# A hybrid encoder step with a routed expert layer: expert tokens moved by indirect transfers instead of selection products

### Which function is being tuned?

```python
def _moe(h, router, wg, wu, wd):
    logits = jnp.einsum('bld,de->ble', h, router).astype(jnp.float32)
    top_v, top_i = lax.top_k(logits, TOP_K)
    gates = jax.nn.softmax(top_v, axis=-1)
    dense_gate = jnp.sum(jax.nn.one_hot(top_i, N_EXPERTS, dtype=jnp.float32) * gates[..., None], axis=-2)
    out = jnp.zeros_like(h)
    for e in range(N_EXPERTS):
        out = out + dense_gate[..., e:e + 1].astype(h.dtype) * _swiglu(h, wg[e], wu[e], wd[e])
    return out
...
        x = x + g2 * f
```

### What does the change do?

The token rows of `hT` are not split any more. ScalarE copies them to `h_tok` and GpSimd stores them to device memory (`h_rows`). For each block, three small products sum, for each slot, its gate and three row numbers (in `h_rows`, in the prompt output, in the sample output); an empty slot gets a number out of bounds, which the transfers leave out. GpSimd fetches the rows of a block by an indirect transfer into `gtok`. The rows of `x` (24 transposes) and `g2` (16 transposes) are turned into token form before the routing, and the rows of `x` are stored to the outputs at once. A finished block's rows are scaled by the slot's gate (ScalarE), multiplied by `g2` of either group (VectorE, pairs 2 and 3 of the next block) and added to the output rows by two indirect transfers with addition. Gather, scatter, `acc`, the transposed selection, the addition to `xT` and the transposes, copies and stores at the end are gone. Cut to its core:

```diff
@@ TensorE, ahead of the wait for h2_ready
+                if l == DEPTH - 1:
+                    for g, (t0, n) in enumerate(TB):
+                        for f in range(2):
+                            o = use(("xt", g, f))
+                            for k in range(4):
+                                last = nc.tensor.transpose(o[0:n, 128 * k:128 * k + 128], xT[...], ident)
+                            full(last, ("xt", g, f))
+                    for g in range(2):
+                        for f in range(2):
+                            o = use(("g2", g, f))
...
                 pe.wait_ge(sem("h2_ready"), l + 1)
@@ TensorE, blocks
-            def scatter(i, some=range(KD)):
...
             def slots(i):
                 pe.wait_ge(sem("pick_ready"), nth(i, 1, 1))
+                pe.wait_ge(sem("slot_cols_ready"), 1)
                 for g, (t0, n) in enumerate(TB):
-                    nc.tensor.transpose(banks[6][:, t0:t0 + n], pick[0:n, g, :].bitcast(F32), ident[0:n, 0:n])
-                for g, (t0, n) in enumerate(TB):
-                    last = mm(banks[7][:, 0:1], pick[0:n, g, :].bitcast(F32), gatei[0:n, g, bass.ds(nth(i, 1), 1)],
+                    last = mm(banks[6][:, 0:4], pick[0:n, g, :], slot_cols[0:n, g, bass.ds(nth(i, 1), 1), :],
                               start=g == 0, stop=g == 2)
...
-            def gather(i, half):
...
             def turn_tokens(i, half):
-                pe.wait_ge(sem("gtok_ready"), nth(i, 2, half + 1))
+                pe.wait_ge(sem("tokens_fetched"), nth(i, 16, 16))
...
                         if p == 1 and not first:
-                            pe.wait_ge(sem("y_split"), nth(i, 2))
+                            pe.wait_ge(sem("y_read"), nth(i, 2))
...
-                    if 2 <= p < 6 and not first:
-                        scatter(after(i, -1), range(2 * p - 4, 2 * p - 2))
-                    if p == 7:
-                        slots(i)
-                    if p in (9, 10) and more:
-                        gather(after(i, 1), p - 9)
+                    if p == 6 and more:
+                        slots(after(i, 1))
                     if p in (11, 12) and more:
                         turn_tokens(after(i, 1), p - 11)
@@ ScalarE: one copy at a time, each waited for
+            def token_rows(name, dst):
+                for g, (t0, n) in enumerate(TB):
+                    for f in range(2):
+                        take(act, (name, g, f))
+                        done(A(dst[0:n, g, 512 * f:512 * f + 512], ps((name, g, f))[0:n, :], ACT.Copy), (name, g, f))
+                        await_done(act, (name, g, f))
+                    act.sem_inc(sem(name + "_copied"), 1)
...
-            def round_y(i):
+            def gate_rows(i):
                 act.wait_ge(sem("u_used"), nth(i, UNITS, UNITS + 3))
-                act.wait_ge(sem("slots_ready"), nth(i, 2, 2))
+                act.wait_ge(sem("slot_set"), nth(i, 1, 1))
                 for u in range(2):
...
+                    A(y_tok[:, 512 * u:512 * u + 512], banks[4 + u][:, :], ACT.Copy, scale=slot_gate[:, 0:1]
+                      ).then_inc(sem("y_read"), 1)
@@ VectorE
-                    done(v.tensor_tensor(ht_lo[0:n, g, part], ps(("ht", g, f))[0:n, :], ht_hi[0:n, g, part].bitcast(F32),
-                                         ALU.subtract), ("ht", g, f))
...
+            link(v.tensor_tensor(o4, oh4, gate.unsqueeze(2).to_broadcast(full4), ALU.mult))
+            v.tensor_copy(slot_cols[:, :, :, 1:4], ...)
+            v.tensor_reduce(slot_cols[:, :, :, 0], o4, AX.X, ALU.add).then_inc(sem("slot_cols_ready"), 1)
...
-            def y_rest(i):
-            def add_scattered(i, some=range(KD)):
-            def gated_to_x(k, src):
+            def slot_rows(i):
+                dve.wait_ge(sem("slots_summed"), nth(i, 1, 1))
+                v.tensor_scalar(row_from[:, :], banks[6][:, 1:2], float(FAR), None, ALU.add)
+                v.tensor_copy(slot_next[:, 0:1], banks[6][:, 0:1])
+                v.tensor_scalar(slot_next[:, 1:3], banks[6][:, 2:4], float(FAR), None, ALU.add
+                                ).then_inc(sem("slot_rows_ready"), 1)
+            def set_slots(i):
+                if not (isinstance(i, int) and i == 0):
+                    dve.wait_ge(sem("rows_added"), nth(i, 32))
+                dve.wait_ge(sem("slot_rows_ready"), nth(i, 1, 1))
+                v.tensor_copy(row_to[:, :], slot_next[:, 1:3])
+                v.tensor_copy(slot_gate[:, :], slot_next[:, 0:1]).then_inc(sem("slot_set"), 1)
+            def gate_features(i, g):
+                if g == 0:
+                    dve.wait_ge(sem("slot_set"), nth(i, 1, 1))
                 for u in range(2):
+                    dve.wait_ge(sem("y_read"), nth(i, 2, u + 1))
                     part = slice(512 * u, 512 * u + 512)
+                    v.tensor_tensor(y_add[:, g, part], y_tok[:, part], g2row[:, g, part], ALU.mult
+                                    ).then_inc(sem("rows_gated"), 1)
...
+                    if p in (2, 3) and not first:
+                        gate_features(after(i, -1), p - 2)
+                    if p == 5:
+                        if more:
+                            choose(after(i, 1))
+                        if not first:
+                            set_slots(i)
+                    if p == 7 and more:
+                        slot_rows(after(i, 1))
@@ GpSimd
+            for g, (t0, n) in enumerate(TB):
+                pool.wait_ge(sem("ht_copied"), g + 1)
+                pool.dma_start(h_rows[t0:t0 + n, :], h_tok[0:n, g]).then_inc(sem("h_stored"), 16)
+            for g, (t0, n) in enumerate(TB):
...
+                pool.dma_start(out[r0:r0 + n, :], x_rows[0:n, g]).then_inc(sem("x_stored"), 16)
+            def fetch_tokens(i):
+                pool.wait_ge(sem("slot_rows_ready"), nth(i, 1, 1))
...
+                pool.indirect_dma_start(gtok[:, :], None, h_rows, bass.IndirectOffsetOnAxis(row_from[:, 0:1], 0),
+                                        bounds_check=T - 1, oob_is_err=False).then_inc(sem("tokens_fetched"), 16)
+            def add_rows(i):
+                for g, last in ((0, SEQ - 1), (1, DEC - 1)):
+                    pool.wait_ge(sem("rows_gated"), nth(i, 4, 2 * g + 2))
+                    pool.sem_inc(sem("add_begun"), 1)
+                    pool.indirect_dma_start(y_out[g], bass.IndirectOffsetOnAxis(row_to[:, g:g + 1], 0), y_add[:, g], None,
+                                            bounds_check=last, oob_is_err=False, compute_op=ALU.add
+                                            ).then_inc(sem("rows_added"), 16)
+                pool.wait_ge(sem("rows_added"), nth(i, 32, 32))
...
+            fetch_tokens(0)
+            pool.wait_ge(sem("x_stored"), 48)
+            fetch_tokens(1)
+            with pool.Fori(0, middle) as i:
+                add_rows((i, 0))
+                fetch_tokens((i, 2))
+            add_rows((middle, 0))
+            add_rows((middle, 1))
```

More of the change, by code:

```diff
@@ L43 @@
 ITEMS = 12
+FAR = 1024
 GRP = ((0, 0, SEQ), (1, SEQ, DEC))
@@ L258, in psum_plan @@
         else:
+            for g in range(3):
+                for f in range(2):
+                    use(("xt", g, f))
+            for g in range(2):
+                for f in range(2):
+                    use(("g2", g, f))
             use(("logits",))
@@ L1082, in _ @@
             down(final, PAIRS - 1, split_at(0, 2))
-            scatter(final)
-            for f in range(2):
-                pe.wait_ge(sem("y_final"), 4 * f + 4)
-                for g, (t0, n) in enumerate(TB):
-                    o = use(("y", g, f))
-                    for k in range(4):
-                        last = nc.tensor.transpose(o[0:n, 128 * k:128 * k + 128],
-                                                   xT[:, (4 * f + k) * T + t0:(4 * f + k) * T + t0 + n], ident)
-                    full(last, ("y", g, f))
         @block.scalar
@@ L1379, in item @@
                     if p == 1 and not first:
-                        round_y(after(i, -1))
+                        gate_rows(after(i, -1))
                     if p or not first:
@@ L1387, in item @@
                         round_unit(after(i, 1), 0, 0)
-                    if p == 8:
-                        slots(i)
-                    if p in (10, 11) and more:
-                        gather_out(after(i, 1), p - 10)
             act.wait_ge(sem("state_out"), 32 * DEPTH)
@@ L1398, in _ @@
             middle = act.value_load(ids[0:1, ITEMS:ITEMS + 1], min_val=NX - 2, max_val=ITEMS - 2)
-            for half in range(2):
-                gather_out(0, half)
             for b in range(2):
@@ L1412, in _ @@
             round_hidden(final, PAIRS - 1)
-            round_y(final)
-            for g, (t0, n) in enumerate(TB):
-                take(act, ("y", g, 0))
-                A(y_tok[0:n, g, 0:512], ps(("y", g, 0))[0:n, :], ACT.Copy).then_inc(sem("y_left_ready"), 1)
+            gate_rows(final)
         @block.vector
@@ L2051, in item @@
```

(20 more changed lines are left out.)

131 lines of the change are left out of this document (49 added, 82 removed).

### What did one profiled run look like?

One profiled execution on the slowest core, in us unless ns is written; L12 is line 12 of the kernel. 1 busy time (PEld: TensorE's weight loads), 2 busy tenths in 40 slices (PEclk: granted clock), 3 DMA queues, 4 the chain that ended last, 5 costly groups with the idle time before them and its releaser, 6 DMA issues.

```text
span 1841.8 us, 26983 instructions
## 1 busy us (share of the span) xinstructions
PE 1727.2 (94%) x9690; PEld 1431.8 (78%) x9690; DVE 1306.6 (71%) x1561; ACT 1048.2 (57%) x1162; POOL 17.2 (1%) x31
## 2 busy tenths in 40 slices
PE   5898988999989988789999999999999999999996
PEld 2797576999969856667888788788888887887885
DVE  2576355454466735578888888888988988888894
ACT  2362433444345433357777777776767777777672
POOL 0000100000000010000000000000000000000000
PEclk9899998999999999779999999999999999999997
DMA  9562355445445312369999999999999999999981
GB/s 355 209 250 81 140 183 225 161 159 187 165 175 204 120 49 98 137 226 367 327 357 351 330 363 349 334 357 335 356 355 332 352 352 329 355 362 329 363 320 49
DMA packets 107754, 480.97 MB, mean 261 GB/s; under 512 B 7712, under 2 KB 7872, under 8 KB 95264
## 3 DMA queue, kind: packets, MB, share of 16 engines
q1 hardware_dynamic: 106128, 475.69, 70.8%
q0 software_dynamic: 1552, 4.28, 0.7%
HBM read 476.97 MB, written 2.97 MB: 261 GB/s over the span
## 4 chain that ended last, share of the span: by engine, by line
PE 86%; DVE 7%; issue 3%; ACT 2%; DMA 1%; DVEq 0%; SPq 0%; POOL 0%; ACTq 0%; POOLq 0%
PE bank L996 16%; PE bank L976 11%; PE bank L978 10%; PE bank L977 10%; PE bank L594 7%; PE bank L596 7%; PE bank L595 7%; PE bank L630 2%; PE bank L602 1%; PE bank L986 1%; PE bank L744 1%; PE bank L609 1%; PE bank L805 1%; ACT u_hi L1329 1%; PE bank L1033 1%
## 5 line engine op out<-in xcount | busy, mean ns | idle before, releaser
L1997 DVE TENSOR_TENSOR u_lo<-xring,u_hi 128x2048 fp32r<-128x2048 f32 x335 | 763.0, 2289 | 110.9 <-ACT u_hi L1329 106.2
L1329 ACT ACTIVATE u_hi<-xring 128x2048 fp32r<-128x2048 f32 x335 | 640.4, 1914 | 52.8 <-PE bank L996 48.6
L976 PE MATMUL bank<-u_hi,hg_hi 128*128 128x512 f32 x896 | 365.3, 408 | 3.4 <-DVE u_lo L1997 2.8
L978 PE MATMUL bank<-u_hi,hg_lo 128*128 128x512 f32 x896 | 352.2, 393 | 0.0
L977 PE MATMUL bank<-u_lo,hg_hi 128*128 128x512 f32 x896 | 350.8, 392 | 0.0
L976 PEld LDWEIGHTS bank<-u_hi,hg_hi 128*128 128x128 f32 x896 | 168.9, 188 | 42.5 <-issue 9.2
L978 PEld LDWEIGHTS bank<-u_hi,hg_lo 128*128 128x128 f32 x896 | 168.7, 188 | 37.4
L977 PEld LDWEIGHTS bank<-u_lo,hg_hi 128*128 128x128 f32 x896 | 169.4, 189 | 30.4
L594 PE MATMUL bank<-hm_hi,wm_hi 128*128 128x288 f32 x480 | 147.7, 308 | 30.7 <-DVE hm_lo L1459 27.4
L996 PE MATMUL bank<-u_hi,at_hi 128*128 128x512 f32 x448 | 139.5, 393 | 6.7 <-DVE at_lo L2016 6.7
L595 PE MATMUL bank<-hm_hi,wm_lo 128*128 128x288 f32 x480 | 144.2, 300 | 0.0
(11 more groups left out here) (315 smaller groups left out, 2454.6 us busy)
## 6 DMA issues: line engine op xcount, KB each, us to landing
xring<-w_moe SPq DMA_DIRECT2D x336, 1024.0 KB, 5.6
ring<-w_ada SPq DMA_DIRECT2D x32, 1536.0 KB, 6.7
ring<-w_win SPq DMA_DIRECT2D x22, 1024.0 KB, 6.6
ring<-w_up SPq DMA_DIRECT2D x22, 1024.0 KB, 4.9
ring<-w_down SPq DMA_DIRECT2D x8, 1408.0 KB, 6.0
ring<-w_wo SPq DMA_DIRECT2D x8, 1024.0 KB, 4.7
ring<-w_wqb SPq DMA_DIRECT2D x2, 1152.0 KB, 5.8
ring<-w_wkvb SPq DMA_DIRECT2D x2, 1024.0 KB, 4.8
```

What stands on the lines that cost most here:

```text
L976: mm(banks[p % 2][:, :], hg_hi[:, k], w_hi, start=k == 0, stop=False)
L978: last = mm(banks[p % 2][:, :], hg_lo[:, k], w_hi, start=False, stop=k == KD - 1)
L1329: A(u_hi[:, split_at(p, c)], xring[:, r * UNITW:(r + 1) * UNITW], ACT.Copy).then_inc(sem("u_hi_done"), counts)
L1997: v.tensor_tensor(u_lo[:, s], xring[:, r * UNITW:(r + 1) * UNITW], u_hi[:, s].bitcast(F32), ALU.subtract).then_inc(sem("u_lo_done"), counts)
```

### What were the times without the change?

| | us |
|---|---|
| median of 3 runs (1840.73 to 1848.92) | 1842.61 |
| the profiled execution | 1843.64 |
| its span, first to last instruction | 1841.8 |
| TensorE busy | 1727.2 (94%) |
| VectorE busy | 1306.6 (71%) |
| ScalarE busy | 1048.2 (57%) |
| GpSimd busy | 17.2 (1%) |

### Faster or slower?

Run time went down by 2.7%.

The changed kernel takes 1793.93 us in the median (1791.07 to 1799.36), the kernel before 1842.53 beside it on the same chip: a ratio of 0.9734, 95% interval 0.9699 to 0.9768. The forecast was 1787 in a range of 1777 to 1824, faster at 0.83. The profiled execution took 1791.07 us with a span of 1789.3, 52.5 us under the span before.

What follows compares the result with a forecast made beforehand. TensorE was taken to bound the expert blocks. 47.7 us removed from it, less 0.8 before the experts, plus 9.6 at the end, gave 56.5 saved: 1786, written as 1787 us, range 1777 to 1824.

Steps and rivals of the forecast that it cites:

- three kinds of pairs: Pairs in the expert blocks with scatter, gather or slot step, longer than plain ones; savings 16.0, 24.8 and 5.7 us.
- VectorE's lateness: Pairs 2 and 3: two gate products each make VectorE 0.65 us late; 2.1 us lost over seven blocks.
- the saving against it: Pairs 0 and 1: y's remainder, which TensorE awaited, goes; 2.1 us saved, so nothing net.
- No price for the DMA: In the blocks, 1.6 MB of new traffic beside 44.0 MB, 373 to 379 GB/s, was counted as costing nothing.
- The waits of the queue: Fill queue: SP waited 392.9 of 500 us for VectorE to return buffers, so the consumer, not memory, holds the fills.
- the 412 GB/s: Rate of the same transfers just before the experts, six fills queued and nobody holding them; taken as available to the blocks.
- the share of 0.95: DMA engines' reported busy share in a block before the change, at 347 GB/s; rival reading: full share gives only 365.
- The head: Stage before the experts, routing to first turned token: 0.8 us lost; bounds a gain of 1.5 and a loss of 4.
- The end: From the first read of the last y to span end: 21.5 us becomes 11.9, 9.6 saved; bounds 12.1 and 2.1 saved.
- Rivals 1, 2 and 4: DMA bounds (0.12, 1804 to 1818); GpSimd issues hold VectorE (0.14, 1805 to 1835); rows fetched late (0.12 with Rival 3).
- Rival 3: Pair 5: VectorE waits for the previous block's adds, delaying TensorE; 1879 us at 30 us per add; 0.12 with the fourth rival.
- L: Time for the second add's issue, both lists and read-add-write; each block pays what exceeds 16.8 us; at 24.4 the gain is spent.

Runs made afterwards that it cites:

- the second version: Changed kernel with ScalarE's copies of y behind the weight unit, gate products spread over pairs 2 to 5, adds' wait and next slots later: 1786.43 us, ratio 0.9681.

### Why was the prediction right, and where not?

- **The bound and the loop: right.** 47.7 us were forecast, all but 1.25 from the excess of three kinds of pairs over a plain one; 46.9 came. The products put back show that TensorE's time is the block's time, to the hundredth.
- **VectorE's lateness: right; the saving against it: wrong.** I had counted 2.1 us lost for the gates and 2.1 saved at the boundary, where y's remainder goes. Spreading the gates gave 1.8 back, so the first held. The saving did not come: ScalarE's copies of y took the remainder's place ahead of a weight unit, and moving them gave 4.0. The step that failed is "where a stall goes, say what is late next", at a boundary where the operand of the next wait changed engines. It hardly shows in the loop's total, and that is partly luck. A plain pair was 8.41 us before, too (1129.95 to 1138.36 in the earlier trace rows); measured against that and not against 8.42 the pieces that went were worth 0.5 us more than I counted, over 50 pairs. The rest of the difference was not taken apart.
- **No price for the DMA: right, and for the reason given.** The waits of the queue and the 412 GB/s were the better signs than the share of 0.95; with four extra loads 28 of 40 slices stood at 402 to 421 GB/s.
- **The head: the fetch was mis-sized.** Forecast 0.8 lost, with 4 as the bound. The routing ahead of the choice gave 0.7 where 0.5 was counted, but by luck: 1.5 behind the logits, less 0.8 beside the memset of `gtok`, for which the sum had no term. That makes 3.4 lost. Behind the choice I had 8.2 us from the choice to the first turn and 11.0 came. Of the 2.8 the fetch is 1.6 (7.45 from its issue to landing, of which the issue is 2.37; I took 0.87 + 5.0), a hand-over of about 1 us from VectorE's list to GpSimd's issue that had no term at all, and 0.3 for the three products, less 0.2 on the three small operations. The estimate of 3.2 us by the Trainium skill (DMA: Bandwidth & Descriptors, Anatomy of one DMA — SWDGE) is farther off, against 7.45 measured; which part of the formula falls short for a list of rows, no run shows.
- **The end: one step failed.** Forecast 11.9 us, came 14.0. The rows of the second group were ready in 3.29 us (forecast 3.4), and a single add behind its own products ends the kernel in 8.4 us (forecast 8.5). But I had counted one add as if the queue were free, and named two in a row only in the bounds. The first add's issue holds GpSimd until 1780, which makes the second 0.9 us later than alone, and behind the first it takes 1.2 to 1.5 us longer than alone from its issue to the end.
- **Rivals 1, 2 and 4: no price here.** The loop is as long without the adds, without the fetches and with two extra loads, and the later fetch of the second version shows no wait.
- **Rival 3: true, but with room.** I had given room for L up to 16.8 us. Issue and landing take 12.8 from the last product, so 3 to 4 us were free. Moving the gates by one pair shows what that rival costs, and that TensorE's clock makes it dearer than its wait.

With 56.5 us forecast and 52.5 in the profiled pair, 2.6 are missing at the head (3.4 lost against 0.8), 2.1 at the end, 0.8 in the loop and 0.3 ahead of the first down product; against that, 2.0 came ahead of the routing, in code that the change does not touch, and that is luck. Between the medians it is 48.6. The forecast's lower bound does not follow from its terms: every gain that it names makes about 1780, not 1777.

### What carries over to other kernels?

When work leaves the bounding engine, read the new order at the places where a wait changed engines: the operation that now stands ahead of a shared queue's next item can take the old stall's place. A transfer by a list is free only while its whole time, issue included, fits into the room behind its last input, so work that room out for every wait on it, and expect to pay the full latency at the first and the last use. A DMA share of 1.00 says little; a queue that waits for its consumer says more.

### What did the runs show of the hardware?

- GpSimd's issue of an indirect add takes longer in the loop, beside VectorE's subtractions and the fills, than at the end, where there are neither: that to y_sample 5.29 us against 1.54, that to y_prompt 3.1 against 1.76. The fetch's grows less, from 2.37 at the head to 2.6. VectorE's subtraction takes 2290 ns with and 2289 without such issues. The Trainium skill (SBUF — State Buffer, Who interferes with whom) says that a VectorE instruction with two SBUF inputs contends with a GpSimd instruction that reads SBUF; here only GpSimd's side shows a price, and that the subtractions cause it was not tried apart.
- A memset of GpSimd and an operation of VectorE that began 0.05 us behind it ended together: VectorE's took 1.05 us and not 0.23.
- After idling 2.79 and 1.76 us in close order TensorE came back at a granted clock of 0.50 for about 6 us; the idle 0.30 us at each block's boundary left it at 1.00.
- The time at which the experts begin differed by up to 11.5 us between profiled executions with the same code before it; why, I did not find out. The latest start goes with a lower granted clock than the earliest (a mean of 0.95 against 0.97 over the first 748 us); which of the two causes the other is open.
